# Two mixer stages of a 12-stage network: an attention head's scores in one step of TensorE, the last retention head in the banks of the other retention heads, and the steps placed anew

## The chip, the cores and the metric

The kernel runs on one core of a Trainium2 chip. The metric is the device time of one execution in microseconds (us). TensorE is called PE in the profile, with PEld for its weight loads; VectorE is DVE, ScalarE is ACT, GpSimd is POOL, and SP issues most of the DMAs.

## The reference, cut to what matters

Twelve stages work on 272 tokens (16 meta tokens and 256 others; later 256) of width 1024. Two of them are mixers: a projection into seven parts, four heads of retention, four heads of differential attention, and a projection out.

```python
D_MODEL, SEQ, N_META, CHUNK = 1024, 256, 16, 128
# per layer l of two:
h = h + 0.5 * swiglu(rmsnorm(h, ffn1_norm[l]), ...)
proj = rmsnorm(h, mix_norm[l]) @ w_in[l]            # 1024 x 3584: rq rk rv rg dq dk dv
# retention, per head (4 heads of 128):
scores = einsum('bhnid,bhnjd->bhnij', qc, kc) * decay_intra
o = o_intra + o_cross
o = (o - mean(o)) * rsqrt(var(o) + EPS) * gn_w
y_ret = silu(g) * o
# differential attention, per head (4 heads, two maps m = 0, 1 of 64 dims each):
s = einsum('bhmid,bhmjd->bhmij', qb, k[:n_keys]) * scale      # causal, blocks of 128 queries
p = softmax(where(allowed, s, -1e30))
a = p[:, :, 0] - lam * p[:, :, 1]
o = a @ v;  y_diff = o * rsqrt(mean(o * o) + EPS) * subln_w * (1 - lambda_init)
h = h + concat([y_ret, y_diff]) @ w_out[l]
h = h + 0.5 * swiglu(rmsnorm(h, ffn2_norm[l]), ...)
```

The blocks of queries are padded in front: 16 queries (the meta tokens) with 16 keys, 128 queries with 144 keys, 128 queries with 272 keys. The second mixer makes outputs for the last 256 tokens only, so it has no block of 16 queries. After the two layers come eight more stages of another network (five more feed-forward stages, a convolution and a dilated attention) that the change does not touch.

## The kernel before, in words

Every stage is a chain of matrix products with the weights as the stationary operand. A weight piece of 8 x 128 x 128 numbers is loaded by SP, and split into a high part (ACT, L775) and a low part (DVE, L1092), into a ring of seven places. A *tile* is one product of a piece with the activations: 8 chunks of the contraction times three matmuls (L1600, L1601, L1602: high x high, high x low, low x high) into one PSUM bank.

A mixer has 28 input tiles in the order of `MIX_TILES` (numbered k = 0 to 27 by `T0[s] + k`), and then 8 output tiles. Input tiles 12 to 27 take turns in two PSUM banks only, 0 and 1, so that tile k waits until DVE has read tile k-2. The output tiles start with one run of four tiles side by side: 32 *turns* of three matmuls each, in the order `OUT_ORDER` of the contraction, so that the attention heads' results are needed first (turns 0, 4, 8, 12) and the retention heads' from turn 16 on.

Between these dense matmuls stand the *steps* of the heads. The order is written out by hand in two tables. `MIX_STEPS` has entries k: (step, head, part). PE does a step within tile k+1, ahead of its chunk number `part`. ACT, DVE and POOL do what they have of the step just after their own work on tile k: ahead of the weight pieces that they split there when it is listed in `SOON`, otherwise behind them. `OUT_STEPS` does the same for turns of the first output run. Each engine does its instructions in this order and waits in place, with semaphores.

The steps of an attention head: D1 scores of the first blocks and their softmax; D2 values turned by token; D3 scores and softmax of the last block (it writes over the first ones in the same SBUF tile, and so waits for T0 ahead of its last operation); T0 and D4 the transposes of the probabilities (T0 first blocks, D4 last block), which ACT copies; O1 values times probabilities (PE L1725 to L1727) and its squares (ACT L941); O2 mean of squares (PE L1735), the root (ACT L812, L814, L816 behind a table load L764 where another table is in), the scaling (DVE L1127, L1348, L1352) and the high and low parts of the result (ACT L948, POOL L683).

The steps of a retention head: R1 values by token (PE L1718, ACT copy L934); R2 scores (PE L1786 to L1788) and decay (DVE L1368); R3 values times scores (PE L1729 to L1731) and squares (ACT L941); R4 mean, root and scaling like O2; R5 the gate (DVE L1375, ACT L948, POOL). The gate itself is the SiLU of tiles 24 to 27 (DVE L1313, then ACT L986), which needs another table of ACT than the root and the exponential.

PSUM banks: 0 and 1 the tiles, 2 and 3 retention heads 0 to 2, 4 and 5 the attention scores of the two maps, 6 and 7 the attention heads' other products, and, before the change, retention head 3 after attention head 3.

## Time and profile before

| | us |
|---|---|
| median of 3 runs (lowest, highest) | 2203.55 (2203.38, 2203.67) |
| the profiled execution's own time | 2201.74 |
| its span, first to last instruction | 2199.9 |
| PE matmul busy in the span | 2178.9 (99%) |
| DVE busy | 1574.4 (72%) |
| ACT busy | 1218.6 (55%) |
| granted clock of TensorE, mean | 0.999 |

The first mixer's scores lie from 226 to 306 us of the span, the second mixer's from 766 to 843 us. A busy matmul record is about 0.29 us long while the next one starts 0.125 us after it, since they overlap in the array. So the spacing of starts tells the cost, not the length of a record. A number in brackets at a row's end is the idle time of the engine before it and what ended it.

### The profile page before, as it was taken

The page shows a single profiled execution, that of the slowest core. Times are in us where ns is not written, and L with a number is a line of the kernel's source. Part 1 is how long each engine was busy: PE and PEld are TensorE (multiplying, and loading weights), DVE is VectorE, ACT ScalarE, POOL GpSimd, SP SyncE. Part 2 cuts the span into 40 slices and gives each one's busy share as a digit, 9 for nine tenths or more (in the row PEclk, how much of TensorE's full clock was granted, in tenths as well). Part 3 has the DMA queues.
Part 4 walks back from the last instruction along what each step waited for, and adds up shares of the span by engine and source line. Part 5 has one row for each costly group of instructions (what it writes and reads, how often), then busy time and mean ns, then how long its engine had stood idle before and what let it go on. Part 6 is the DMA issues. An engine that isn't in the chain of part 4 may idle for free.

```text
span 2199.9 us, 38557 instructions
## 1 busy us (share of the span) xinstructions
PE 2178.9 (99%) x15552; PEld 2045.7 (93%) x15552; DVE 1574.4 (72%) x2656; ACT 1218.6 (55%) x2020; POOL 434.5 (20%) x468
## 2 busy tenths in 40 slices
PE   9999999999999999999999999999999999999999
PEld 9999999999999999888988999889888899998888
DVE  7655867665665686876696687866775789887863
ACT  6444455444544455665565445655655576675652
POOL 1000522420350141231052000420330000000430
PEclk9999999999999999999999999999999999999999
DMA  9645435975785543665465554755555565573653
GB/s 273 209 159 187 151 118 132 238 181 182 195 209 181 173 149 97 192 210 173 154 226 186 186 188 154 229 177 187 192 187 162 145 195 165 156 219 127 222 179 105
DMA packets 424657, 393.25 MB, mean 179 GB/s; under 512 B 16047, under 2 KB 421423, under 8 KB 424480
## 3 DMA queue, kind: packets, MB, share of 16 engines
q1 hardware_dynamic: 411856, 375.01, 54.7%
q0 software_dynamic: 12336, 15.51, 3.5%
q8 instruction: 124, 2.03, 0.4%
q14 instruction: 53, 0.43, 0.1%
q10 hardware_dynamic: 288, 0.27, 0.0%
HBM read 389.20 MB, written 7.41 MB: 180 GB/s over the span
## 4 chain that ended last, share of the span: by engine, by line
PE 85%; DVE 8%; ACT 3%; DMA 2%; issue 1%; SPq 0%; ACTq 0%; DVEq 0%
PE ps L1602 28%; PE ps L1598 25%; PE ps L1600 15%; PE ps L1601 15%; DVE t L1092 2%; DMA t<-attn_w_qkv 2%; DVE t L1526 1%; DVE t L1127 1%; DVE t L1469 1%; DVE t L1465 1%; DVE t L1479 1%; ACT t L812 1%; ACT t L814 1%; ACT t L816 1%; PE ps L1690 0%
## 5 line engine op out<-in xcount | busy, mean ns | idle before, releaser
L1602 PE MATMUL ps<-t 128*128 128x256 f32 (+1 forms) x5504 | 1563.5, 284 | 0.0
L1602 PEld LDWEIGHTS ps<-t 128*128 128x128 f32 x5504 | 1038.8, 189 | 0.1
L1092 DVE TENSOR_TENSOR t<-t 128x1024 fp32r<-128x1024 f32 (+1 forms) x724 | 875.7, 1226 | 178.3 <-ACT t L775 178.0
L1600 PE MATMUL ps<-t 128*128 128x272 f32 (+1 forms) x3084 | 892.0, 289 | 0.6 <-DVE t L1557 0.6
L1601 PE MATMUL ps<-t 128*128 128x272 f32 (+1 forms) x3084 | 883.2, 286 | 0.0
L775 ACT ACTIVATE t<-t 128x1024 fp32r<-128x1024 f32 (+1 forms) x724 | 732.1, 1030 | 266.8 <-PE ps L1602 237.7
L1598 PE MATMUL ps<-t 128*128 128x512 f32 x2420 | 847.4, 394 | 0.0
L1600 PEld LDWEIGHTS ps<-t 128*128 128x128 f32 x3084 | 582.0, 189 | 7.7 <-issue 2.5
L1601 PEld LDWEIGHTS ps<-t 128*128 128x128 f32 x3084 | 584.2, 189 | 0.9
L1598 PEld LDWEIGHTS ps<-t 128*128 128x128 f32 x2420 | 454.4, 188 | 103.7
L715 POOL TENSOR_TENSOR t<-t 128x256 f32<-128x256 f32 x110 | 100.9, 917 | 737.7 <-ACT t L883 737.7
L873 ACT ACTIVATE t<-ps 128x256 f32<-128x256 f32 x220 | 83.0, 378 | 138.6 <-PE ps L1602 138.3
L738 POOL DMA_DIRECT2D bias_bands<-bias_rows x128 | 104.9, 827 | 216.6 <-PE ps L1602 171.6
L708 POOL TENSOR_TENSOR t<-t 128x256 fp32r<-128x256 f32 x110 | 126.9, 1154 | 9.5 <-ACT t L866 9.5
L788 ACT ACTIVATE t<-t 128x256 fp32r<-128x256 f32 (+1 forms) x96 | 49.9, 531 | 95.6 <-DVE t L1171 84.4
L903 ACT ACTIVATE t<-t 128x272 fp32r<-128x272 f32 x66 | 28.4, 431 | 114.1 <-DVE t L1266 114.0
L1127 DVE SCALAR_TENSOR_TENSOR t<-ps,t 128x512 f32<-128x512 f32 (+2 forms) x52 | 28.7, 552 | 79.3 <-ACT t L816 78.7
L1232 DVE TENSOR_TENSOR t<-ps,t 128x256 f32<-128x256 f32 x110 | 46.7, 424 | 52.2 <-ACT t L873 49.4
L866 ACT ACTIVATE t<-t 128x256 fp32r<-128x256 f32 x110 | 45.4, 413 | 65.4 <-DVE t L1236 65.4
L1225 DVE TENSOR_TENSOR t<-ps,t 128x256 f32<-128x256 f32 x110 | 46.1, 419 | 47.5 <-ACT t L873 47.0
L1236 DVE TENSOR_TENSOR t<-t 128x256 f32<-128x256 f32 x110 | 69.3, 630 | 0.0
L752 POOL DMA_DIRECT2D t<-bias_bands x16 | 8.8, 552 | 285.7 <-DVE t L1483 226.6
(193 smaller groups left out, 1537.9 us busy)
## 6 DMA issues: line engine op xcount, KB each, us to landing
t<-ffn_w_in SPq DMA_DIRECT2D x88, 1024.0 KB, 5.4
t<-ffn_w_gate SPq DMA_DIRECT2D x42, 1024.0 KB, 5.5
t<-ffn_w_up SPq DMA_DIRECT2D x42, 1024.0 KB, 7.4
t<-attn_w_qkv SPq DMA_DIRECT2D x72, 512.0 KB, 5.0
t<-ffn_w_down SPq DMA_DIRECT2D x32, 1024.0 KB, 5.3
t<-ffn_w_out SPq DMA_DIRECT2D x32, 1024.0 KB, 5.2
t<-w_in SPq DMA_DIRECT2D x28, 1024.0 KB, 5.0
t<-ffn_w_down SPq DMA_DIRECT2D x16, 768.0 KB, 4.4
```

Source lines behind the costliest of these rows:

```text
L708: pool.tensor_tensor(a[:, j, 1, 0:SEQ], us[:, j % 2, 0:SEQ], f32(a[:, j, 0, 0:SEQ]), ALU.subtract).then_inc(S["al"], 1)
L715: pool.tensor_tensor(sl[:, j % 2, 0:SEQ], sl[:, j % 2, 0:SEQ], rstd[:, META:T], ALU.mult).then_inc(S["factor"], 1)
L738: pool.dma_start(bands.ap()[n, 64 * r:64 * r + 64, q, c:end].rearrange("i (k j) -> k i j", j=64), bass.AP(scr, n * NSEG * P + seg * P + 63 ...
L775: act.activation(whi[:, plan.place[n], 0:nk, :], raw[:, u % NRAW, 0:nk, half * P:half * P + P], ACT.Copy).then_inc(S["hi"], 1)
L873: act.activation(part[:, m, :], ps[:, plan.bank[t], SEQ:2 * SEQ], ACT.Copy).then_inc(S["part"], 1)
L1092: dve.tensor_tensor(wlo[:, plan.place[n], 0:nk, :], raw[:, u % NRAW, 0:nk, half * P:half * P + P], f32(whi[:, plan.place[n], 0:nk, :]), AL ...
L1127: dve.scalar_tensor_tensor(s, ms, EPS, s, ALU.add, ALU.mult).then_inc(S[sem], 1)
L1236: dve.tensor_tensor(us[:, i, 0:N], us[:, i, 0:N], sl[:, i, 0:N], ALU.mult).then_inc(S["prod"], 1)
L1598: pe.matmul(ps[:, r.banks[j], :].rearrange("p (m n) -> p m n", m=2), hi, both(k), start=i == 0, stop=False)
L1600: pe.matmul(o, hi, xhi, start=i == 0, stop=False)
L1601: pe.matmul(o, hi, xlo, start=False, stop=False)
L1602: ins = pe.matmul(o, lo, xhi, start=False, stop=i == r.nk - 1)
```

## The change

The scores of all blocks of a head are now one step (D1), into other columns of the same two banks (`SCORES`), and each uses 128 stationary columns, where the block of 16 queries had 16. D3 has no matmul left. Retention head 3 has banks 2 and 3, as the other retention heads, and follows head 2 there; its values take slot 0 of the SBUF tile of values. Tiles 12 and 13 (`dq` 2, `dk` 2) change places. The two tables of steps are written anew, `SOON` as well.

```diff
 MIX_STEPS = {
-    4: [("D1", 0, 0)], 6: [("D2", 0, 0)], 8: [("T0", 0, 0), ("D3", 0, 0)], 10: [("D4", 0, 0), ("D1", 1, 0)],
-    11: [("D2", 1, 0), ("O1", 0, 0)], 12: [("O2", 0, 0), ("R1", 0, 0), ("R2", 0, 5)],
-    13: [("T0", 1, 0), ("D3", 1, 0)], 15: [("D4", 1, 0), ("R3", 0, 0), ("D1", 2, 3)],
...
-    23: [("O2", 2, 0), ("R1", 2, 0), ("D3", 3, 4)], 24: [("T0", 3, 0), ("R2", 2, 4)], 25: [("R5", 0, 0)],
-    26: [("D4", 3, 0), ("R3", 2, 0), ("R5", 1, 0)], 27: [("O1", 3, 0), ("O2", 3, 0), ("R4", 2, 0), ("R5", 2, 0)]}
+    4: [("D1", 0, 1)], 6: [("D2", 0, 0)], 7: [("D3", 0, 0), ("T0", 0, 7)],
+    10: [("D4", 0, 0), ("D1", 1, 0), ("O1", 0, 4)], 11: [("D2", 1, 0), ("O2", 0, 2)],
+    12: [("R1", 0, 0), ("R2", 0, 6), ("T0", 1, 7)], 13: [("D3", 1, 0)],
...
+    23: [("O2", 2, 0), ("R1", 2, 0), ("D3", 3, 4)], 24: [("T0", 3, 0), ("R2", 2, 2)],
+    25: [("R5", 0, 0), ("R5", 1, 5)], 26: [("R3", 2, 0), ("R4", 2, 1), ("D4", 3, 4)],
+    27: [("O1", 3, 0), ("R2", 3, 0), ("O2", 3, 0), ("R1", 3, 0)]}
 
 SOON = {
-    ("D2", 1), ("D3", 1), ("D4", 3), ("O1", 3), ("O2", 0), ("R2", 1)}
+    ("D2", 1), ("O1", 3), ("O2", 0), ("R3", 2)}
 
 OUT_STEPS = {
-    4: [("R2", 3), ("R1", 3)], 12: [("R3", 3)], 14: [("R4", 3)], 16: [("R5", 3)]}
+    4: [("R5", 2)], 12: [("R3", 3)], 14: [("R4", 3)], 16: [("R5", 3)]}
...
-                def scores(i, group):
+                def scores(i):
...
-                    if group:
-                        w.wait_ge(S["dmax"], blocks(l, i, 0, len(groups(l)[0]) - 1))
-                    elif i:
+                    if i:
                         w.wait_ge(S["dmax"], blocks(l, i - 1, 1, 0))
...
-                    for a0, z in groups(l)[group]:
+                    for a0, z in groups(l)[0] + groups(l)[1]:
                         for m in range(2):
-                            ins = pe.matmul(ps[0:z - a0, 4 + m, COL[a0]:COL[a0] + z], qk[64 * m:64 * m + 64, qi, a0:z],
+                            ins = pe.matmul(ps[:, 4 + m, SCORES[a0]:SCORES[a0] + z], qk[64 * m:64 * m + 64, qi, a0:a0 + P],
                                             qk[64 * m:64 * m + 64, ki, 0:z], start=True, stop=True)
```

PE within tile 11 of the first mixer (after tile 10), before: the transposes D4 of head 0, then D1 of head 1, which is the blocks of 16 and of 128 queries for two maps.

```order
L1602 MATMUL ps<-t 128x272
L1702 MATMUL ps<-t 128x128
L1704 MATMUL ps<-t 128x128
L1706 MATMUL ps<-t 128x128
L1690 MATMUL ps<-t 16x16 x2
L1690 MATMUL ps<-t 128x144 x2
L1600 MATMUL ps<-t 128x272
```

The same place now (L1707, L1709, L1711 are the transposes, L1695 the scores, L1605 to L1607 a tile's matmuls):

```order
L1607 MATMUL ps<-t 128x272
L1707 MATMUL ps<-t 128x128
L1709 MATMUL ps<-t 128x128
L1711 MATMUL ps<-t 128x128
L1695 MATMUL ps<-t 128x16 x2
L1695 MATMUL ps<-t 128x144 x2
L1695 MATMUL ps<-t 128x272 x2
L1605 MATMUL ps<-t 128x272
```

The third block's scores have moved here from a step of their own three tiles later, and the first block's have 128 rows instead of 16.

PE behind tile 27 of the first mixer, before: O1 of head 3, then two means (O2 of head 3, R4 of retention head 2), then the output run.

```order
L1602 MATMUL ps<-t 128x272
L1725 MATMUL ps<-t 128x272
L1726 MATMUL ps<-t 128x256
L1727 MATMUL ps<-t 128x128
L1735 MATMUL ps<-t 128x272 x2
L1600 MATMUL ps<-t 128x272
```

The same place now (L1730 to L1732 are O1, L1787 to L1789 R2, L1740 the mean, L1723 R1):

```order
L1607 MATMUL ps<-t 128x272
L1730 MATMUL ps<-t 128x272
L1731 MATMUL ps<-t 128x256
L1732 MATMUL ps<-t 128x128
L1787 MATMUL ps<-t 128x272
L1788 MATMUL ps<-t 128x144
L1789 MATMUL ps<-t 128x16
L1740 MATMUL ps<-t 128x272
L1723 MATMUL ps<-t 128x128 x3
L1605 MATMUL ps<-t 128x272
```

R2 and R1 of retention head 3 have moved here from turn 4 of the output run, and the mean of retention head 2 has gone ahead, into tile 27.

ACT at the end of the first mixer's input tiles, before, from the SiLU of tile 26 to the root of attention head 3 (L986 SiLU, L961 and L964 the copies of D4, L775 a weight piece, L941 squares, L948 a result's high part, L764 a table load, L812 to L816 the root):

```order
L986 ACTIVATE t<-t 128x272
L961 ACTIVATE t<-ps 128x384
L964 ACTIVATE t<-ps 16x272
L775 ACTIVATE t<-t 128x1024
L941 ACTIVATE t<-ps 128x272
L948 ACTIVATE t<-t 128x272
L986 ACTIVATE t<-t 128x272
L941 ACTIVATE t<-ps 128x272
L775 ACTIVATE t<-t 128x1024
L764 ACT_TABLE_LOAD
L812 ACTIVATE t<-ps,t 128x272
```

The same now, every line number 7 higher:

```order
L993 ACTIVATE t<-t 128x272
L948 ACTIVATE t<-ps 128x272
L782 ACTIVATE t<-t 128x1024
L771 ACT_TABLE_LOAD
L819 ACTIVATE t<-ps,t 128x272
...
L968 ACTIVATE t<-ps 128x384
L971 ACTIVATE t<-ps 16x272
L993 ACT_TABLE_LOAD
L993 ACTIVATE t<-t 128x272
L948 ACTIVATE t<-ps 128x272
L782 ACTIVATE t<-t 128x1024
L771 ACT_TABLE_LOAD
```

The root of retention head 2 now lies between the SiLUs of tiles 26 and 27, with a table load on either side of it, and the copies of D4 have moved behind it.

## Rows read from the trace of the kernel before

**Rows 1.** The page: busy time by engine, and the chain that ended last
```profile
PE 2178.9 (99%) x15552; PEld 2045.7 (93%) x15552; DVE 1574.4 (72%) x2656; ACT 1218.6 (55%) x2020; POOL 434.5 (20%) x468
PE 85%; DVE 8%; ACT 3%; DMA 2%; issue 1%; SPq 0%; ACTq 0%; DVEq 0%
```

**Rows 2.** Waits of PE: engine, line, releaser: us in total, times, longest
```profile
PE ps L1786 <- DVE t L1127: 3.0, 2, 1.5
PE ps L1729 <- ACT t L934: 1.6, 2, 0.8
```

**Rows 3.** Timeline of PE around three score steps: start us, us, what
```profile
225.40 0.29 PE L1602 MATMUL ps<-t 128*128 128x272 f32 x1
225.62 0.66 PE L1690 MATMUL ps<-t 64*16 64x16 f32 x8
...
226.44 0.29 PE L1601 MATMUL ps<-t 128*128 128x272 f32 x1
...
305.14 0.29 PE L1602 MATMUL ps<-t 128*128 128x272 f32 x1
...
306.25 0.29 PE L1601 MATMUL ps<-t 128*128 128x272 f32 x1
...
765.70 0.29 PE L1602 MATMUL ps<-t 128*128 128x272 f32 x1
...
766.59 0.29 PE L1601 MATMUL ps<-t 128*128 128x272 f32 x1
```

**Rows 4.** The scores' weight loads: duration ns min/median/max, first and last start, forms
```profile
L1690 PEld LDWEIGHTS ps<-t x80: 88/183/186, 225.6 to 842.8; 64*128 64x128 f32 x64, 64*16 64x16 f32 x16
```

**Rows 5.** Timeline of PE where it waits in the first mixer, and tile 26's end
```profile
246.47 0.33 PE L1702 MATMUL ps<-t 128*128 128x128 f32 x1 [0.42 <-DVE t L1339]
...
314.79 0.29 PE L1602 MATMUL ps<-t 128*128 128x272 f32 x1
...
320.95 1.18 PE L1735 MATMUL ps<-t 128*128 128x272 f32 x4 [0.49 <-ACT t L941]
...
325.09 0.72 PE L1786 MATMUL ps<-t 128*128 128x272 f32 x2 [1.45 <-DVE t L1127]
...
330.83 0.70 PE L1729 MATMUL ps<-t 128*128 128x272 f32 x2 [0.78 <-ACT t L934]
```

**Rows 6.** Timeline of ACT in the first mixer
```profile
252.31 0.47 ACT L934 ACTIVATE t<-ps 128x384 f32<-128x384 f32 x1
...
315.59 0.43 ACT L986 ACTIVATE t<-t 128x272 f32<-128x272 f32 x1 [0.73 <-DVE t L1313]
...
316.30 0.37 ACT L964 ACTIVATE t<-ps 16x272 f32<-16x272 f32 x1
...
320.79 1.05 ACT L775 ACTIVATE t<-t 128x1024 fp32r<-128x1024 f32 x1
321.86 1.28 ACT L764 ACT_TABLE_LOAD   x1
323.15 0.49 ACT L812 ACTIVATE t<-ps,t 128x272 f32<-128x272 f32 x1
...
326.08 0.43 ACT L948 ACTIVATE t<-t 128x272 fp32r<-128x272 f32 x1 [1.52 <-DVE t L1352]
...
330.22 0.47 ACT L934 ACTIVATE t<-ps 128x384 f32<-128x384 f32 x1
```

**Rows 7.** Timeline of DVE at the end of the first mixer, last row of the second
```profile
313.96 0.43 DVE L1375 TENSOR_TENSOR t<-t 128x272 f32<-128x272 f32 x1
315.12 0.44 DVE L1313 TENSOR_TENSOR t<-ps,t 128x272 f32<-128x272 f32 x1 [0.72 <-PE ps L1602]
...
324.60 0.44 DVE L1127 SCALAR_TENSOR_TENSOR t<-ps,t 128x272 f32<-128x272 f32 x1 [3.63 <-ACT t L816]
...
851.89 0.42 DVE L1313 TENSOR_TENSOR t<-ps,t 128x256 f32<-128x256 f32 x1 [0.29 <-PE ps L1602]
```

**Rows 8.** The page: costliest groups, the splitting of weight pieces on DVE
```profile
L1092 DVE TENSOR_TENSOR t<-t 128x1024 fp32r<-128x1024 f32 (+1 forms) x724 | 875.7, 1226 | 178.3 <-ACT t L775 178.0
```

More of the change, by code:

```diff
@@ L929, in by_token @@
                 def by_token(kind, i, bank):
-                    o, back = ps[:, bank, :], 2 if kind == "d" else 1
+                    o = ps[:, bank, :]
                     w.wait_ge(*of_head("tm", l, kind, i))
-                    if i >= back:
-                        w.wait_ge(*of_head("mixv", l, kind, i - back))
-                    act.activation(vk[:, i % 2 if kind == "d" else 2, :, :], o[:, 0:3 * P].rearrange(
+                    if (kind, i) in VALUES_BEFORE:
+                        w.wait_ge(*of_head("mixv", l, *VALUES_BEFORE[kind, i]))
+                    act.activation(vk[:, VALUES[kind, i], :, :], o[:, 0:3 * P].rearrange(
                         "p (k n) -> p k n", k=3), ACT.Copy).then_inc(S["vk_" + kind], 1)
@@ L971, in step @@
                     elif what == "R1":
[L972 removed]
+                        by_token("r", i, 2)
                     elif what == "R3":
[L974 removed]
+                        squared("r", i, 1, 2)
                     elif what == "R4":
[L976 removed]
+                        rooted("r", i, 1, 3)
                     elif what == "R5":
@@ L1321, in softmax @@
                             dve.tensor_tensor_reduce(
-                                out=sm[0:r, m, c], in0=ps[0:r, 4 + m, c], in1=mk, scale=1.0, scalar=-3.0e38,
+                                out=sm[0:r, m, c], in0=ps[0:r, 4 + m, SCORES[a0]:SCORES[a0] + z], in1=mk, scale=1.0, scalar=-3.0e38,
                                 op0=ALU.add, op1=ALU.max, accum_out=st[0:r, v + m:v + m + 1]).then_inc(S["dve"], 1)
@@ L1363, in step @@
                     elif what == "R2":
-                        other = 3 if lane else 7
                         w.wait_ge(S["rsc"], 4 * l + i + 1)
@@ L1721, in mix_values @@
                 def mix_values(kind, i, lane, bank):
-                    aT, v, o, a0 = lanes[lane][0], vk[:, i % 2 if kind == "d" else 2, :, :], ps[:, bank, :], META - cq
+                    aT, v, o, a0 = lanes[lane][0], vk[:, VALUES[kind, i], :, :], ps[:, bank, :], META - cq
                     w.wait_ge(*of_head("vk", l, kind, i))
@@ L1751, in step @@
                 def step(what, i):
-                    lane = 1 if i < 3 else 0
-                    bank, other = (2, 3) if lane else (6, 7)
                     if what == "D1":
-                        scores(i, 0)
+                        scores(i)
                     elif what == "D2":
@@ L1761, in step @@
                         turn(i, 0)
-                    elif what == "D3":
-                        scores(i, 1)
                     elif what == "D4":
@@ L1776, in step @@
                             w.wait_ge(S["evac"], T0[s] + 12)
-                        by_token("r", i, bank)
+                        by_token("r", i, 2)
                     elif what == "R2":
@@ L1785, in step @@
                         q, k = qk[:, i, :], qk[:, 4 + i, :]
-                        pe.matmul(ps[:, other, cq:T], k[:, 0:P], q[:, cq:T], start=True, stop=True)
-                        pe.matmul(ps[:, other, T:2 * T - P], k[:, P:2 * P], q[:, P:T], start=True, stop=True)
-                        pe.matmul(ps[:, other, 2 * T - P:NDEC], k[:, T - P:T], q[:, 2 * P:T], start=True,
+                        pe.matmul(ps[:, 3, cq:T], k[:, 0:P], q[:, cq:T], start=True, stop=True)
+                        pe.matmul(ps[:, 3, T:2 * T - P], k[:, P:2 * P], q[:, P:T], start=True, stop=True)
+                        pe.matmul(ps[:, 3, 2 * T - P:NDEC], k[:, T - P:T], q[:, 2 * P:T], start=True,
                                   stop=True).then_inc(S["rsc"], 1)
@@ L1791, in step @@
                         w.wait_ge(S["rdec"], 4 * l + i + 1)
-                        mix_values("r", i, lane, bank)
+                        mix_values("r", i, 1, 2)
                     elif what == "R4":
-                        mean("r", i, lane, other)
+                        mean("r", i, 1, 3)
                 project(runs[0], normed(s, 6))
```

23 lines of the change are left out of this document (11 added, 12 removed), and 8 rows, old and new, of tables (MIX_STEPS, MIX_TILES).

## The prediction

> **What bounds the kernel now.** I read the page's busy times and its chain first. PE is busy 99% of the span and makes 85% of the chain [rows 1]. So the time is the number of PE's instructions times their spacing, plus the few places where PE stands still. A change can pay only by taking spacing away from PE or by ending such a stop. I then read the waits of PE, line by line. In the mixers the two long ones come twice each, once per mixer: 3.0 us on the DVE operation L1127, and 1.6 us on the ACT copy L934 [rows 2]. The timeline of PE shows where they are in the first mixer: at the very end of its input tiles and in the first output run, 0.49, 1.45 and 0.78 us of idle time, and one of 0.42 us early on [rows 5]. The second mixer has the three late ones in the same form (3.0 = 1.45 + 1.5, 1.6 = 0.8 + 0.8) [rows 2]. Last I followed ACT and DVE through the same window, since they release PE there [rows 6, 7].
>
> A wait costs more than its idle time, because the array has to fill again. In the late window of the first mixer PE goes from tile 26's last matmul at 314.79 to the start of R3 of retention head 3 at 330.83, which is 16.04 us [rows 5]. The work of PE in between is one tile (3.0 us), twelve turns of three matmuls at 0.125 us (4.5 us) and eight steps of about 5.0 us together (each product runs as two passes, and a pass of 272 columns takes 0.23 us: the four of L1735 in rows 5 take 1.18 us, less the 0.27 that the last record outlasts its turn), 12.5 us. So 3.5 us are lost in that window, against 2.7 us of idle time shown.
>
> **The scores in one step.** A step's price is the stretch from the last dense matmul ahead of it to the second one behind it, less the 0.25 us that two dense matmuls take anyway. For the blocks of 16 and 128 queries that is 226.44 - 225.40 - 0.25 = 0.79 us, for the last block 306.25 - 305.14 - 0.25 = 0.86 us [rows 3], 1.65 us a head. In the second mixer the first step has only one block and costs 766.59 - 765.70 - 0.25 = 0.64 us [rows 3], so 1.50 us a head. The matmuls are as many after the change as before. What goes is one entry and one exit of the group, where PE changes between matmuls of 64 rows and of 128 rows. The gap ahead of the step is 225.62 - 225.40 = 0.22 us instead of 0.125, and the way back costs about as much again, so 0.2 us a head. Against it stands the first mixer's 16-query block, which now loads 128 stationary columns: 0.183 instead of 0.088 us a load [rows 4]. The two maps' loads run side by side in their halves of the rows, and of the 0.1 us in either pass I take less than half as exposed, 0.08 us a head. So 4 x 0.12 + 4 x 0.20 = 1.3 us less; bounds 0.6 (twice the load's price and half the saving) and 1.8.
>
> The Trainium skill ("TensorE: Matmul & The Clock Gate", section on LDWEIGHTS) says that a weight load takes its number of columns divided by 1.2 ns, whatever the rows. By it the load of 128 columns is 93 ns longer than that of 16, the rows show 95 (0.183 - 0.088), so they agree; exposed in full in both passes it would be 0.19 us a head, and the saving of the first mixer nil (0.4 us less in the sum).
>
> **The early wait.** The 0.42 us of [rows 5] at 246.47 is D4 of head 0, which waits for the softmax of the last block on DVE. DVE does that block's softmax one tile earlier now (k = 7 instead of 8), and PE's D4 stays behind tile 10. A tile is 3.0 us, so the wait ends: 0.5 us less with the refill, once.
>
> **New waits in the middle.** O2 of head 0 comes in tile 12, 0.75 us behind D2 of head 1, and both use bank 7. PE cannot write the mean until ACT has copied D2's result. ACT did that copy at 252.31, right behind its exponentials of head 1 [rows 6], and these stay where they are, since DVE's backlog sets them. PE is at that mean at about 252.8: D4 at 246.0 without its wait, then D4 0.3, the scores 1.5, O1 1.1, a tile 3.0, D2 0.3 and six matmuls 0.75 us. The copy (0.47 us) ends at about 253.2, with the square of O1 now in front of it. So 0.5 us more in the first mixer. In the second, where the softmax has one block less, I take 0.1. Bounds 0 and 1.2 together. D3 of head 1 is no longer in SOON, so its softmax on DVE stands behind a weight piece, 1.23 us on the mean [rows 8], and D4 of head 1 behind it starts about 0.2 us late. Near tile 24 the scores of the last block of head 3 no longer hold PE back by 0.86 us, while DVE works as late as before, so tile 26 finds its bank read 0.1 to 0.2 us late. I take 0.7 us for these, both mixers; bounds 0 and 2.
>
> **The late window, first mixer.** I count from E, the start of tile 26's last matmul (314.79 before). Before, the SiLU of tile 26 is at E + 0.8 [rows 6], and DVE had 0.72 us to spare ahead of it [rows 7]. Now DVE has R5 of retention head 1 in front (0.43 us [rows 7]) and PE is some 0.8 us earlier against DVE, so the SiLU starts at E + 1.2 to 1.3. From there ACT's row is: SiLU and squares of retention head 2 to 2.0; PE's mean waits for them (it could start at 1.4, so 0.6 us is lost); a weight piece, 1.05 us, to 3.0; a table load, 1.28 us, to 4.3; the root, 324.60 - 323.15 = 1.45 us, to 5.75; the two copies of D4, 0.37 us each, to 6.5 [rows 6, 7]. PE is ready for O1 of head 3 at 5.5 and waits for these copies: 1.0 us lost. Then comes a second table load to 7.8, SiLU and squares of head 3 to 8.5, and PE fills that time with O1 and R2 of retention head 3, so its mean waits almost not at all. Then a piece to 9.5, the third load to 10.8, the root to 12.2, three DVE operations in 326.08 - 324.60 = 1.48 us to 13.7, the high part L948 to 14.0 and the copy L934 with its release, 330.83 - 330.22 = 0.61 us [rows 5, 6]: R3 starts at E + 14.6. Before it was E + 16.04. So the window gives 1.4 us. PE's own work in it would have been done at 12.5, so it still stands still for 2.1 us, in other places: a mean, O1, and R3.
>
> The second mixer has 256 columns for 272 in these rows, so PE's work is some 0.45 us shorter, and with the same waits [rows 2] its window is 15.6 us before. ACT's and DVE's operations are shorter too (0.42 for 0.44 us), but DVE has only 0.29 us to spare at tile 26 instead of 0.72 [rows 7], so my chain ends at 14.6 us again: 1.0 us. For each window I take bounds of +0.5 and -2.5 us.
>
> What is behind R3 does not change: R4 comes two turns later and its result is needed at turn 28, as before.
>
> **The sum.** -1.3 - 0.5 + 0.6 + 0.7 - 1.4 - 1.0 = -2.9 us. Against the profiled execution's own time of 2201.74 that is 2198.8. That execution is 1.8 us under the median of the runs, 2203.55, so the median after is 2200.6 us (-0.13%). A measurement of this kernel can tell about 0.2%, 4.4 us, from no change; the forecast lies inside.
>
> **The rivals.**
> A: the waits of the late windows go altogether. For it speaks that R2 and R1 now stand between the two steps that waited, and that both have PE work in front. Then, with no new wait in the middle, the windows give 3.5 us each: -1.3 - 0.5 - 7.0 = -8.8, 2194.8 us. Against it speaks that ACT's chain from tile 26's SiLU to the copy L934 is 14.6 us long by its own durations, three table loads of 1.28 us included, and PE's work only 12.5.
> B: the windows give nothing, since ACT's chain is as long as the old one: two added loads (2.6 us) eat what R2, R1 and the earlier root save. -1.3 - 0.5 + 1.3 = -0.5, 2203.0 us.
> C, slower than before: DVE's backlog reaches PE. D3 of head 1 stands behind a piece, R5 of retention head 1 ahead of tile 26's reading, and the tiles have two banks only. If at two places in each mixer PE waits for one piece copy and one reading of a tile, 1.23 + 0.44 = 1.7 us [rows 7, 8], the sum is -2.9 - 0.7 + 6.8 = +3.2, 2206.8 us. It decides from the point where DVE reads a tile over 3 us after its end: then the tile after next stands. Against it: DVE is busy 72% [rows 1] and had 0.72 us to spare at tile 26.
> D: a switch of tables costs more than the load. The row says that Ln starts at 323.15, where the load ends at 323.14 [rows 6], so nothing is seen behind it. If 1.4 us of draining came with each of the two added switches, both windows would be 17.4 us long, 1.4 and 1.8 us more than before: -1.3 - 0.5 + 1.3 + 3.2 = +2.7, 2206.3 us.
> The Trainium skill ("ScalarE: Activation LUTs", section on what ACT_TABLE_LOAD costs) puts 1.38 us of draining to every switch, 2.66 us in all; this is the rule of D, and the trace so far does not bear it out.
>
> **How the numbers follow.** The forecast 0.60, with a range of its own of 2198.6 to 2202.4. A 0.13, B 0.16, C 0.08, D 0.03. Faster by over 0.2% means under 2199.1: A and a good quarter of the forecast, 0.28. Slower by over 0.2% means over 2208.0: the far half of C and D, 0.05. Within: 0.67. The range that holds it 8 times in 10 reaches toward A to 2197.3 and toward C to 2204.0.
>
> **What would show it.** Right: in PE's waits of the new profile L1787 (R2) has left the list, and O1 of head 3 waits for the copy of D4, about 0.9 us in each mixer; R3 waits for the copy of R1, 0.4 us; R3 of retention head 3 starts 14.6 us after tile 26's last matmul; a score step costs 1.5 us (first mixer) and 1.3 (second); D4 of head 0 no longer waits; ACT shows three table loads of 1.28 us in the window. Wrong: waits of PE on a tile's bank (on DVE's reading or rotation), a gap behind the loads on ACT, or a window that is as long as before.

## The result, and the profile after

The changed kernel takes 2197.81 us (median of 15 runs, 2196.00 to 2199.65), the kernel before beside it 2201.85 us (15 runs, 2199.92 to 2205.07). The medians differ by 4.0 us, which is 0.18% (their quotient is 0.9982). The ratio of the runs, as it was recorded with its interval, is 0.9979, 95% interval 0.9972 to 0.9986: faster by about 0.2%, at the limit that I had named, and clear of no change. The same kernel measured once more, beside runs of its own of the kernel before, gave 0.9974 (0.9964 to 0.9983). The likeliest case of the prediction, no change that can be told, did not come; its sum of -2.9 us was too small.

The page of the changed kernel, answering to [rows 1], has PE's busy time 5.7 us lower and the same chain:

```profile
PE 2173.2 (99%) x15552; PEld 2042.2 (93%) x15552; DVE 1577.3 (72%) x2656; ACT 1223.6 (56%) x2024; POOL 439.7 (20%) x468
PE 85%; DVE 8%; ACT 3%; DMA 2%; issue 1%; SPq 0%; ACTq 0%; DVEq 0%
```

Its span is 2196.2 us, that of before 2199.9. Where the 3.7 us went is read from PE's timeline with two marks in each mixer: the norm's mean ahead of tile 4 (L1620, now L1625) and the mean of R4 of retention head 3 (L1735, now L1740). Between these marks lies all that the change moves on PE; I call it the stretch. Before:

```profile
214.53 0.62 PE L1620 MATMUL ps<-t 128*128 128x272 f32 x2
...
332.59 0.39 PE L1735 MATMUL ps<-t 128*128 128x272 f32 x1
...
755.04 0.39 PE L1620 MATMUL ps<-t 128*128 128x272 f32 x1
...
868.84 0.59 PE L1735 MATMUL ps<-t 128*128 128x256 f32 x2
```

And after:

```profile
216.31 0.62 PE L1625 MATMUL ps<-t 128*128 128x272 f32 x2
...
331.66 0.62 PE L1740 MATMUL ps<-t 128*128 128x272 f32 x2
...
754.11 0.39 PE L1625 MATMUL ps<-t 128*128 128x272 f32 x1
...
865.63 0.38 PE L1740 MATMUL ps<-t 128*128 128x256 f32 x1
```

The stretches fall from 118.06 to 115.35 us and from 113.80 to 111.52 us, together 5.0 us. From the first one's end to the second one's start it is 422.45 us in both kernels, and behind the second one 1331.1 us before and 1330.5 after. What is left is the beginning, 214.53 against 216.31: two waits for the first weights are 4.4 us instead of 0.6 in this execution. In the other profiled executions the first mark falls at 214.2 to 216.0 us and the part behind the second stretch takes 1330.0 to 1334.1 us whatever the kernel. So neither is an effect of the change: the beginning hides 1.8 us of the gain in this one profile, and the end adds 0.6. To the end belongs a fall of TensorE's clock far behind the mixers: in the profile of before it was granted at one half from 1757.8 to 1761.2 us, in that of the changed kernel this doesn't come. This is why single runs here are read by their stretches. The two executions of the changed kernel agree in them within 0.02 us (115.35 and 111.52 in one, 115.33 and 111.52 in the other).

PE's waits, answering to [rows 2] (engine, line, releaser: us in total, times, longest):

```profile
PE ps L1605 <- DVE t L1562: 4.4, 2, 3.3
...
PE ps L1730 <- ACT t L971: 1.4, 2, 0.8
PE ps L1740 <- ACT t L948: 0.6, 2, 0.4
PE ps L1740 <- ACT t L941: 0.5, 1, 0.5
PE ps L1734 <- ACT t L941: 0.5, 2, 0.3
```

R2 (L1787 now, 3.0 us before) has left the list. In its place stand O1 of head 3 (L1730), the means (L1740) and R3 (L1734), all short. The rows of these waits in PE's timeline, answering to [rows 5]; the mean that waits 0.53 is O2 of head 0, and the two rows without a bracket in the list are the last matmuls of tile 26 in either mixer:

```profile
254.91 0.73 PE L1740 MATMUL ps<-t 128*128 128x272 f32 x2 [0.53 <-ACT t L941]
...
315.62 0.30 PE L1607 MATMUL ps<-t 128*128 128x272 f32 x1
...
317.47 0.73 PE L1740 MATMUL ps<-t 128*128 128x272 f32 x2 [0.25 <-ACT t L948]
...
321.79 0.73 PE L1730 MATMUL ps<-t 128*128 128x272 f32 x2 [0.63 <-ACT t L971]
...
329.91 0.70 PE L1734 MATMUL ps<-t 128*128 128x272 f32 x2 [0.18 <-ACT t L941]
...
849.76 0.28 PE L1607 MATMUL ps<-t 128*128 128x256 f32 x1
...
863.94 0.45 PE L1734 MATMUL ps<-t 128*128 128x256 f32 x1 [0.34 <-ACT t L941]
```

The late windows, from tile 26's last matmul to R3 of retention head 3, are 329.91 - 315.62 = 14.29 us and 863.94 - 849.76 = 14.18 us; before they were 16.04 and 15.58. ACT's row through the first window, answering to [rows 6]:

```profile
316.70 0.43 ACT L993 ACTIVATE t<-t 128x272 f32<-128x272 f32 x1
...
318.38 1.28 ACT L771 ACT_TABLE_LOAD   x1
319.68 0.49 ACT L819 ACTIVATE t<-ps,t 128x272 f32<-128x272 f32 x1
...
321.37 0.37 ACT L971 ACTIVATE t<-ps 16x272 f32<-16x272 f32 x1
321.75 1.28 ACT L993 ACT_TABLE_LOAD   x1
323.05 0.43 ACT L993 ACTIVATE t<-t 128x272 f32<-128x272 f32 x1
...
324.72 1.28 ACT L771 ACT_TABLE_LOAD   x1
326.02 0.49 ACT L819 ACTIVATE t<-ps,t 128x272 f32<-128x272 f32 x1
```

There are the three loads of 1.28 us, and each function starts 0.01 to 0.02 us behind the load's end (318.38 + 1.28 = 319.66, Ln at 319.68). The draining of rival D isn't seen: 1.38 us a switch by the Trainium skill ("ScalarE: Activation LUTs", what ACT_TABLE_LOAD costs), nothing here.

The score steps, answering to [rows 3]:

```profile
227.56 0.29 PE L1607 MATMUL ps<-t 128*128 128x272 f32 x1
227.78 1.20 PE L1695 MATMUL ps<-t 64*128 64x16 f32 x12
...
229.13 0.29 PE L1606 MATMUL ps<-t 128*128 128x272 f32 x1
...
765.15 0.29 PE L1607 MATMUL ps<-t 128*128 128x272 f32 x1
...
766.50 0.29 PE L1606 MATMUL ps<-t 128*128 128x272 f32 x1
```

By the measure of the prediction a head costs 229.13 - 227.56 - 0.25 = 1.32 us in the first mixer and 766.50 - 765.15 - 0.25 = 1.10 us in the second. Forecast were 1.5 and 1.3.

### The profile page after: what moved, and what is told of

The parts are those of the page before. It is cut to its first block, busy times and chain, and to the rows that moved or that the text cites. A ratio compares the mean times of both kernels' runs of the same rounds, so it can differ in the third digit from the quotient of the medians.

```text
span 2196.2 us, 38563 instructions
## 1 busy us (share of the span) xinstructions
PE 2173.2 (99%) x15552; PEld 2042.2 (93%) x15552; DVE 1577.3 (72%) x2656; ACT 1223.6 (56%) x2024; POOL 439.7 (20%) x468
## 4 chain that ended last, share of the span: by engine, by line
PE 85%; DVE 8%; ACT 3%; DMA 2%; issue 1%; SPq 0%; ACTq 0%; DVEq 0%
PE ps L1607 28%; PE ps L1603 25%; PE ps L1605 15%; PE ps L1606 15%; DVE t L1099 2%; DMA t<-attn_w_qkv 2%; DVE t L1531 1%; DVE t L1134 1%; DVE t L1474 1%; DVE t L1470 1%; DVE t L1484 1%; ACT t L819 1%; ACT t L821 1%; ACT t L823 1%; ACT t L782 0%
## 5 line engine op out<-in xcount | busy, mean ns | idle before, releaser
L1607 PE MATMUL ps<-t 128*128 128x256 f32 (+1 forms) x5504 | 1562.3, 284 | 0.0
L1607 PEld LDWEIGHTS ps<-t 128*128 128x128 f32 x5504 | 1037.7, 189 | 0.1
L1605 PE MATMUL ps<-t 128*128 128x272 f32 (+1 forms) x3084 | 890.8, 289 | 4.4 <-DVE t L1562 4.4
L1605 PEld LDWEIGHTS ps<-t 128*128 128x128 f32 x3084 | 580.8, 188 | 10.4 <-issue 6.3
```

Source lines behind the costliest of these rows:

```text
L1605: pe.matmul(o, hi, xhi, start=i == 0, stop=False)
L1607: ins = pe.matmul(o, lo, xhi, start=False, stop=i == r.nk - 1)
```

## The experiments

All lengths are of one profiled execution each; "window" is the late window, and the stretches are the marks above.

| kernel | stretch 1 | stretch 2 | window 1 | window 2 |
|---|---|---|---|---|
| before | 118.06 | 113.80 | 16.04 | 15.58 |
| changed | 115.35 | 111.52 | 14.29 | 14.18 |
| changed, once more (a2_after) | 115.33 | 111.52 | 14.29 | 14.20 |
| e1_split | 116.58 | 112.13 | 14.07 | 13.84 |
| e2_merge | 117.25 | 112.66 | 16.06 | 15.60 |
| e3_narrow | 115.27 | 112.21 | 14.30 | 14.19 |
| e4_double | 116.58 | 113.39 | 14.30 | 14.21 |
| e8_window | 116.32 | 112.03 | 14.05 | 13.82 |
| e5_soon | 116.22 | 112.92 | 15.16 | 14.99 |
| e6_gate | 114.76 | 111.34 | 13.78 | 13.48 |
| e7_parts | 115.23 | 112.02 | 13.77 | 13.49 |
| e9_log | 114.03 | 109.98 | 13.04 | 12.73 |
| e10_dve | 115.72 | 112.05 | 14.27 | 14.19 |
| e11_decay | 118.21 | 114.82 | 13.03 | 12.73 |

**The price of a score step.** Four kernels ask it.

The changed kernel with the scores in two steps again (e1_split):

```diff
-                    for a0, z in groups(l)[0] + groups(l)[1]:
+                    for a0, z in groups(l)[group]:
...
+                    elif what == "D3":
+                        scores(i, 1)
```

> The changed kernel with the scores of a head's last block in a step of their own again (at the places where D3 stands in the table: parts 0, 0, 0 and 4 behind tiles 7, 13, 19 and 23), everything else as in the changed kernel. Measured by the stretch of PE from the norm's mean (ahead of tile 4) to the mean R4 of retention head 3, which is 118.06 us in the first mixer and 113.80 in the second before the change, 115.35 and 111.52 after it. Theory 1 (a pass in the middle of a long score step has its weight load behind the pass ahead of it, so that joining saves load time): the steps cost 0.79 to 0.9 and 0.86 us again, the stretches are 1.3 and 1.6 us longer, 116.7 and 113.1. Theory 2 (joining saves one entry and one exit only, 0.2 us a head, and the rest of the gain came from elsewhere): the stretches are 0.8 us longer each, 116.1 and 112.3.

The second of the two steps in PE's timeline:

```profile
235.83 0.29 PE L1607 MATMUL ps<-t 128*128 128x272 f32 x1
236.05 0.73 PE L1696 MATMUL ps<-t 64*128 64x272 f32 x4
...
236.94 0.29 PE L1606 MATMUL ps<-t 128*128 128x272 f32 x1
```

It costs 236.94 - 235.83 - 0.25 = 0.86 us, the first 0.87, together 1.73 where the joined step costs 1.32: 0.40 us a head. In the second mixer it is 0.65 + 0.85 against 1.10, the same 0.40. The single starts of the passes tell which places make it. A pass of 272 columns is followed by the next pass 0.22 us later when it stands within the group, but by 0.33 us when it is a step's first pass. The last pass of the 144-column block is followed at once (0.12 us) when another block comes behind it, but only after 0.21 us at a step's end. The way in costs 0.22 us where dense matmuls follow each other at 0.125, and the first dense matmul behind a step has 0.23 us to the next. These are four places of 0.1 us each for one seam. The stretches grow by 1.23 and 0.61 us, less than the 4 x 0.40 that PE's work grows by. In the first mixer that is near Theory 1 (116.7 us), in the second below even Theory 2 (112.3). The rest can be followed from tile to tile in PE's starts. In the changed kernel PE comes early at some places and loses times that are mostly too short for the list of waits: in the second mixer 0.24 us each in the tiles that begin with D4 of head 1 and T0 of head 3, 0.18 ahead of tile 26, and 0.36 at the mean of the late window. With the scores split PE is later by as much, and these 1.0 us are gone; in the first mixer they are 0.13, 0.14 and 0.23.

The kernel before with the joined scores alone (e2_merge):

```diff
-                        scores(i, 0)
+                        scores(i)
...
-                    elif what == "D3":
-                        scores(i, 1)
```

> The kernel before with only the scores joined in one step (at D1's places); table of steps, banks and order of tiles as before. Theory 1: a step costs 1.33 us in the first mixer and 1.10 in the second, the stretches of PE are 118.06 - 1.3 = 116.8 and 113.80 - 1.6 = 112.2 us, with the waits of the late window as before (0.49, 1.45, 0.78 us) and D4 of head 0 still waiting 0.4 us. Theory 2: 117.3 and 113.0. If joining the scores shifted the late window as well, R3 of retention head 3 would not start 16.0 us after tile 26's last matmul.

The steps cost 1.33 and 1.10 us, as in the changed kernel, and the windows stay at 16.06 and 15.60. The stretches fall by 0.81 and 1.14 us only, of 1.3 and 1.6 that PE saves: the steps have the cost of Theory 1, the first stretch is that of Theory 2, the second lies between the two. In the first mixer 0.34 of the difference stands ahead of D4 of head 0, whose wait grows from 0.42 to 0.76 us, as DVE's softmax is no earlier, and 0.15 at T0 of head 3; in the second mixer 0.25 stands at T0 of head 3 and 0.2 ahead of tile 26. So joining the scores takes 2.9 us of work off PE, and by either experiment 1.8 to 2.0 us of it reach the stretches.

The 16-query block with 16 stationary columns instead of 128 (e3_narrow), and the last block computed twice (e4_double):

```diff
-    ins = pe.matmul(ps[:, 4 + m, ...], qk[64 * m:64 * m + 64, qi, a0:a0 + P],
+    ins = pe.matmul(ps[0:z - a0, 4 + m, ...], qk[64 * m:64 * m + 64, qi, a0:z],
```

> The changed kernel with 16 instead of 128 stationary columns and rows in the first block's scores (first mixer only). If the wider load is exposed, the two pairs of passes of this block take 0.04 and 0.11 us instead of 0.13 and 0.11, the step 0.08 us less, 1.24 us, and the first mixer's stretch 115.0 us; if it lies behind other work, the step stays at 1.33 us and the stretch at 115.35. The second mixer is the control: 111.5 us in both.

```diff
-                    for a0, z in groups(l)[0] + groups(l)[1]:
+                    for a0, z in groups(l)[0] + groups(l)[1] + groups(l)[1]:
```

> The changed kernel with the last block's scores computed twice in the same step (the same product into the same place), which shows what one more block costs inside the group. Theory 1: two passes of 272 columns with their loads hidden, 2 x 0.225 = 0.45 us a head, steps of 1.77 and 1.55 us, each stretch 1.8 us longer: 117.15 and 113.3. If every pass pays its load (0.1 us), as it does in a step of one block: 0.65 us a head, steps of 1.98 and 1.75 us, 117.95 and 114.1.

The narrow block makes the step 1.25 us: the wide load costs 0.08 us a head, as forecast. The stretch falls by 0.08 us only, since waits take the rest back (ahead of O2 of head 0 it is 0.67 instead of 0.53 us). The second mixer has no such block and was the control; its stretch grew by 0.7 all the same, since 0.49 us of wait came up ahead of O2 of head 0 that the changed kernel didn't have there. This wait comes and goes in the second mixer, where all these kernels have the same steps: e3, e5 and e6 have it (0.43 to 0.49 us), e4, e9, e10 and both runs of the changed kernel don't. It makes the stretches of the second mixer uncertain by some 0.6 us. The doubled block in PE's timeline:

```profile
225.43 0.29 PE L1607 MATMUL ps<-t 128*128 128x272 f32 x1
225.65 1.66 PE L1695 MATMUL ps<-t 64*128 64x16 f32 x16
...
227.47 0.29 PE L1606 MATMUL ps<-t 128*128 128x272 f32 x1
```

227.47 - 225.43 - 0.25 = 1.79 us, 0.46 more, for two more passes of 272 columns in either map. The stretches grow by 1.23 and 1.87 us; of the first mixer's 4 x 0.46 us the wait ahead of O2 of head 0 gives back 0.53, as it is gone there. So within a group a pass costs its columns (0.23 us), the load lies behind the pass ahead of it, and the two maps run side by side. The Trainium skill says the same in general ("TensorE: Matmul & The Clock Gate", what each phase is for: the next load is pulled ahead of running matmuls if their row groups don't conflict or it goes to the background weight buffer); the trace shows where in this kernel passes get longer, at the change between 64 and 128 rows. Whether it is an exposed load there, no run shows.

**The late window by itself.** The kernel before with the end of each mixer as in the changed kernel (e8_window), together with the banks of retention head 3 and the entries of R3 of retention head 2 and D4 of head 3 in `SOON`. The scores are in two steps, but the block of 16 queries keeps its 128 stationary columns:

```diff
-    25: [("R5", 0, 0)],
-    26: [("D4", 3, 0), ("R3", 2, 0), ("R5", 1, 0)], 27: [("O1", 3, 0), ("O2", 3, 0), ("R4", 2, 0), ("R5", 2, 0)]}
+    25: [("R5", 0, 0), ("R5", 1, 5)], 26: [("R3", 2, 0), ("R4", 2, 1), ("D4", 3, 4)],
+    27: [("O1", 3, 0), ("R2", 3, 0), ("O2", 3, 0), ("R1", 3, 0)]}
...
-    4: [("R2", 3), ("R1", 3)], 12: [("R3", 3)], 14: [("R4", 3)], 16: [("R5", 3)]}
+    4: [("R5", 2)], 12: [("R3", 3)], 14: [("R4", 3)], 16: [("R5", 3)]}
```

> Only the end of each mixer is as in the changed kernel: the last retention head in banks 2 and 3, the steps of tiles 25 to 27 and the four steps behind the tiles of the changed kernel; scores in two steps and all steps of tiles 4 to 24 as before. Theory (the late window gains by itself, independent of the joined scores): from tile 26's last matmul to the step R3 of retention head 3 14.1 us in the first mixer and 13.8 in the second, as the kernel with split scores (e1_split) had it, instead of 16.0 and 15.6; the mixers' stretches 118.05 - 1.97 = 116.1 and 113.80 - 1.75 = 112.05 us, the whole some 3.7 us below the kernel before, up to 2 us of it hidden by the start of the kernel in one profiled run. Rival (the window gains only because the joined scores bring PE there earlier): windows within 0.3 of 16.04 and 15.58, stretches as before.

Windows 14.05 and 13.82, which is 1.99 and 1.76 us less, and stretches -1.74 and -1.77 us, as forecast within 0.25; the 0.26 us between window and stretch in the first mixer are the wide loads. The window's gain doesn't need the joined scores; it is even 0.23 and 0.36 us larger without them.

**What sets the window.** First only the order of ACT's copies (e5_soon):

```diff
-    ("D2", 1), ("O1", 3), ("O2", 0), ("R3", 2)}
+    ("D2", 1), ("O1", 3), ("O2", 0), ("R3", 2), ("R4", 2), ("D4", 3)}
```

> The changed kernel with two of ACT's steps placed otherwise in the late window: R4 of retention head 2 (root) ahead of tile 27's copies instead of behind them, and D4 of head 3 likewise, so that ACT gives O1 of head 3 its input sooner. Theory 1 (the window's length is set by the chain squares, table load, SiLU, table load, logarithm on ACT, which goes on whatever the order of the copies): the wait ahead of O1 of head 3 (0.63 and 0.77 us) is gone, but the wait comes back ahead of the mean of O2 of head 3, 0.6 to 0.9 us, and the window stays at 14.3 and 14.2 us within 0.2. Rival 2 (the wait at O1 is the cost itself): the window is 0.6 to 0.8 us shorter in both mixers, 13.7 and 13.4.

Neither came. In the first mixer the wait at O1 of head 3 stayed at 0.47 us, one of 0.86 us arose behind it, and the windows grew by 0.87 and 0.81. ACT's row, and PE's mean in the second fence:

```profile
315.71 0.38 ACT L948 ACTIVATE t<-ps 128x272 f32<-128x272 f32 x1
316.89 1.28 ACT L771 ACT_TABLE_LOAD   x1 [0.81 <-PE ps L1740]
...
322.61 0.43 ACT L993 ACTIVATE t<-t 128x272 f32<-128x272 f32 x1
```

```profile
323.37 0.72 PE L1740 MATMUL ps<-t 128*128 128x272 f32 x2 [0.86 <-ACT t L948]
```

In the changed kernel the piece's copy (1.05 us) filled the time in which ACT waits for PE's mean. Taken out of that gap it left 0.81 us of idle time, for the table load stands behind the wait, and the copy itself now stood in the chain ahead of tile 27's SiLU: that begins 8.30 us behind tile 26's end instead of 7.43. That is the 0.87 us. So the chain is the cause that Theory 1 named, but "whatever the order of the copies" was wrong: the piece's copy is free in the gap and costs its length outside it.

Then one pair of table loads less (e6_gate): tile 27's SiLU goes behind the root of O2 of head 3, and the logarithm's table is loaded behind R3's squares of retention head 3.

```diff
                         squared("r", i, 1, 2)
+                        if i == 3:
+                            log_exp()
...
                         rooted("d", i, 0, 7)
+                        if i == 3:
+                            gate(27, 3)
```

> As e5_soon, and the SiLU of tile 27's gate is moved behind the root of O2 of head 3 on ACT, and the table for the logarithm is loaded right behind R3's squares of retention head 3. One pair of 1.28 us table loads thereby leaves the chain inside the window. Theory 1 (the chain of table loads sets the window): the waits ahead of O1 and O2 of head 3 go, window 13.1 us in the first mixer and 12.9 in the second (PE's own work there 12.5 us and 0.4 to 0.6 of waits left). Rival 2 (DVE's steps or PE's queue set it): the window is over 13.8 in both, and the waits have other releasers, DVE's rows.

Windows 13.78 and 13.48: 1.4 and 1.5 us less than e5_soon. The root of O2 of head 3 begins 8.80 us behind tile 26's end instead of 11.27 (322.80 - 314.00, and 325.58 - 314.31 in e5_soon), and with that PE's waits at the mean of O2 (0.86 and 0.83 us) and at R3 (0.18 and 0.34) are gone. The saving is these waits with their refill, not the length of the table load, though the two are near each other. The windows are still 0.6 us longer than I had written, because the wait at O1 of head 3 was still there (0.47 and 0.57 us). Behind it stands the 0.80 us for which ACT waits ahead of the first table load. So the table was loaded ahead of that wait as well (e9_log):

```diff
-                        if i == 3:
+                        if i >= 2:
                             log_exp()
```

> As e6_gate, and the table for the logarithm is loaded behind R3's squares of retention head 2 as well, while ACT waits for PE's mean, instead of behind that wait. In e6_gate the load began 1.18 us behind the squares' start, when the mean had come (gap of 804 ns), so that the chain root, D4's copies, O1 of head 3 began 0.8 to 1.1 us later than it had to. Theory 1 (that chain on ACT is what PE waits for at O1 of head 3, 0.47 and 0.57 us): the wait is gone or under 0.1 us, windows 13.3 us in the first mixer and 12.9 in the second, 0.5 us below e6_gate in each and 1.0 and 1.3 below the changed kernel; the whole 1.5 to 2.5 us below the changed kernel, ratio to the kernel before 0.997. Rival 2 (another wait takes its place at once: R1 of head 3 or the main matmuls of the projection): windows of 13.7 and 13.4 as e6_gate had them.

PE and ACT in its first window:

```profile
313.54 0.30 PE L1614 MATMUL ps<-t 128*128 128x272 f32 x1
...
315.37 0.72 PE L1747 MATMUL ps<-t 128*128 128x272 f32 x2 [0.24 <-ACT t L948]
...
326.58 0.62 PE L1741 MATMUL ps<-t 128*128 128x272 f32 x2
```

```profile
315.34 1.28 ACT L771 ACT_TABLE_LOAD   x1
```

The load now lies beside PE's mean, and PE's waits at O1, O2 and R3 are gone; of the window's 13.04 us all but the 0.24 of the mean and its refill is PE's own work. The stretches are 1.3 and 1.5 us below the changed kernel. A quarter of a microsecond of each is given back behind the stretch, where the moved SiLU makes the result of retention head 3 late: from the first stretch's end to the second one's start it is 422.70 us instead of 422.45, and behind the second one PE waits 0.18 us for POOL. Whole executions: 2196.00 us median (6 runs) beside 2197.33 for the changed kernel and 2203.21 for the kernel before on the same chip; ratio to before 0.9966 (0.9952 to 0.9979). Its interval to the kernel before lies clear of one. The median is 1.3 us below the changed kernel's, where I had written 1.5 to 2.5. Against the changed kernel (0.9974, 0.9964 to 0.9983) the intervals overlap, so the whole executions don't show it ahead, only the stretches do.

The changed kernel once more, unaltered, was run beside it (a2_after):

> The changed kernel once more, unaltered, beside e9_log on the same chip, as its measure. All theories: 0.9979 of the kernel before within its interval, stretches 115.35 and 111.52 us within 0.7 (the wait ahead of O2 of head 0 comes and goes), windows 14.3 and 14.2.

Both stretches came back within 0.02 us, and the ratio within its interval.

**Where a wait is worth nothing.** e6_gate with O2 of head 0 and R4 of retention head 2 later within their tiles (e7_parts):

```diff
-    ... 11: [("D2", 1, 0), ("O2", 0, 2)],
+    ... 11: [("D2", 1, 0), ("O2", 0, 6)],
...
-    ... 26: [("R3", 2, 0), ("R4", 2, 1), ("D4", 3, 4)],
+    ... 26: [("R3", 2, 0), ("R4", 2, 2), ("D4", 3, 4)],
```

> As e6_gate, and two steps placed later inside their tiles: O2 of head 0 after six main matmuls of tile 11 instead of two, R4 of retention head 2 after two of tile 26 instead of one. Theory 1 (each of these waits is a step placed ahead of what it needs, and main matmuls can fill it): the 0.53 us ahead of O2 of head 0 in the first mixer and the 0.25 to 0.4 us ahead of R4 go; windows 12.7 and 12.3 us, stretches near 113.0 and 109.6 us against 115.35 and 111.52, the whole about 4 us below the changed kernel, 0.996 of the kernel before. Rival 2 (the waits are passed on to the steps behind): stretches within 0.5 us of those of e6_gate, the whole at most 0.5 us below it.

Rival 2 won, and more than that: both waits went, and both stretches grew, by 0.47 and 0.68 us. In the late window the time saved at the mean came back at once at O1 of head 3, whose wait is 0.85 and 0.92 us instead of 0.47 and 0.57, so the windows stayed at 13.77 and 13.49. The growth is all at D4 of head 1. What DVE did and what PE waited for:

```profile
266.03 0.17 DVE L1343 RECIPROCAL t<-t 128x2 f32<-128x2 f32 x1 [1.19 <-ACT t L932]
...
266.82 0.50 DVE L1353 SCALAR_TENSOR_TENSOR t<-t 128x272 f32<-128x272 f32 x1
```

```profile
267.38 0.33 PE L1714 MATMUL ps<-t 128*128 128x128 f32 x1 [1.10 <-DVE t L1353]
```

D4 of head 1 waits 1.10 us for the softmax on DVE. From its first operation of O2 of head 0 on (256.04) DVE has no pause until the first half of that softmax is done (264.84): three operations of O2, weight pieces, two rotations and the decays between them, another piece, the maxima. Then it waits 1.19 us for ACT's exponentials, which need those maxima, and finishes the softmax. The later mean moved this row back by 0.5 us, and PE, early by as much, stood there for both. The median is 2198.03 us (11 runs) beside 2201.13, ratio 0.9984 (0.9975 to 0.9993).

Is DVE the bound there in the changed kernel too, whose waits of PE list none at D4 of head 1? The decays of retention head 0 done twice (e10_dve):

```diff
+    if i == 0:
+        dve.tensor_tensor(lanes[1][0][:, cq:], ps[:, 3, cq:NDEC], dec[:, i, cq:], ALU.mult).then_inc(S["dve"], 1)
+        w.wait_ge(S["dve"], own.up())
```

> The changed kernel with the decay multiplication of retention head 0 (DVE, 0.59 us) done twice in each mixer. Theory 1 (from the mean of head 0's O2 on to D4 of head 1 DVE's backlog is the bound, with 168 ns of slack ahead of the next tile's eviction in the first mixer and 27 ns in the second): PE waits 0.4 to 0.5 us ahead of D4 of head 1 in the first mixer and 0.6 in the second, and the stretches grow by that. Rival 2 (DVE's work there is hidden, PE is the bound): no wait over 0.1 us and stretches within 0.15 of 115.35 and 111.52.

```profile
267.16 0.33 PE L1710 MATMUL ps<-t 128*128 128x128 f32 x1 [0.28 <-DVE t L1346]
...
803.29 0.33 PE L1710 MATMUL ps<-t 128*128 128x128 f32 x1 [0.56 <-DVE t L1346]
```

The stretches grew by 0.37 and 0.53 us for 0.6 us of added work (the idle time itself, 0.28 us in the first mixer, is less than the 0.4 to 0.5 that I had written). So DVE's row has a quarter of a microsecond of slack there, or less, and of the 0.53 us that PE waits ahead of O2 of head 0 in the changed kernel at least half would come back at D4 of head 1.

Last, e9_log with O2 of head 0 as in e7_parts and the decays behind the softmax (e11_decay):

```diff
-    12: [("R1", 0, 0), ("R2", 0, 6), ("T0", 1, 7)], 13: [("D3", 1, 0)],
+    12: [("R1", 0, 0), ("T0", 1, 7)], 13: [("D3", 1, 0)], 14: [("R2", 0, 0)],
```

> As e9_log, with O2 of head 0 after six main matmuls of tile 11, as in e7_parts, and retention head 0's step R2 two tiles later (tile 14), so that DVE's 0.6 us decay multiplication comes behind the softmax of head 1. In e7_parts the wait saved at O2 of head 0 came back as 1.1 and 1.4 us ahead of D4 of head 1, and D4 began 52.9 us behind the norm's mean. Theory 1 (DVE's row of operations sets D4 of head 1): D4 of head 1 begins 52.3 us behind the norm in the first mixer and the wait ahead of it shrinks to 0.5; the stretch is 0.5 us below the order without this move, the same as or 0.1 us below e9_log. Rival 2 (the wait comes from elsewhere than DVE's row, as from ACT's exponentials alone): D4 of head 1 stays at 52.9 and the wait at 1.1.

The wait ahead of D4 of head 1 shrank to 0.31 us, D4 being 0.4 us earlier behind the norm than in e7_parts: DVE's row sets it. But the decays now stand behind a further weight piece, and R3 of retention head 0 waited for them, which I had not foreseen: the stretches grew by 4.2 and 4.8 us against e9_log, where I had written none. The wait alone is 2.3 us. PE's row, and a table of the time behind it (start:end, us, PE busy, granted clock, DMA share, GB/s):

```profile
269.49 0.72 PE L1741 MATMUL ps<-t 128*128 128x272 f32 x2 [2.29 <-DVE t L1380]
```

```profile
269.50:270.90 1.40, 1.40 (x9) 1.00 0.00 0
270.90:273.00 2.10, 2.10 (x14) 0.52 0.08 7
273.00:274.00 1.00, 1.00 (x8) 0.50 0.78 247
274.00:275.00 1.00, 1.00 (x8) 0.80 1.08 372
```

After the two waits of 0.31 and 2.29 us close together TensorE's clock is granted at one half (1.2 for 2.4 GHz) from about 271.0 to 274.4. Dense matmuls then start every 0.23 us, and the score step costs 2.46 us instead of 1.32, its twelve matmuls falling into that time. The 3.4 us at half the clock cost about 1.7 us. With the refill behind the two waits and 0.4 us in which a tile waits for its bank, less the wait ahead of O2 of head 0 that is gone, that makes the 4.2 us. The second mixer has the same fall from 810.3 to 813.7, behind waits of 0.35 and 2.22 us.

## Why the prediction was wrong, point by point

- **The scores in one step: the mechanism right, the term mis-sized.** This step failed most. Forecast 4 x 0.12 + 4 x 0.20 = 1.3 us; measured 4 x 0.33 + 4 x 0.40 = 2.9. I had counted one way in and one way back as 0.2 us a head. e1_split shows that a seam has four places of 0.1 us: those two, and the first pass behind it (0.33 for 0.22 us) and the last pass ahead of it (0.21 for 0.12). What makes these passes longer, a load that isn't overlapped or something else, no run takes apart. The rows had it: a last block of 0.86 us [rows 3] is more than its two passes of 0.23 us and 0.2 us of seam. I used that number for the whole step and did not ask what it was made of. The other half of the term, 0.08 us for the wide load of the 16-query block, was right (e3_narrow: 1.25 against 1.33). Of the 2.9 us only 1.8 to 2.0 reach the stretches (e1_split, e2_merge); the rest comes back as the new waits below.
- **The late windows: the chain right, its length 0.3 to 0.4 us too long.** Forecast E + 14.6 in both, measured 14.29 and 14.18, so -3.15 us instead of -2.4. My chain had tile 26's SiLU at E + 1.2 to 1.3 (it was 1.08), the piece ended at 3.0 (2.7), and the D4 copies at 6.5 (6.1). The loads and roots were as written; the rest of the difference arose where one operation of ACT follows another at once: the next starts 0.1 us ahead of the record's end (316.70 + 0.43 = 317.13, the squares at 317.04), and I had set them end to end. The waits stood where the prediction put them: a mean (0.25, forecast 0.6), O1 on the D4 copy (0.63, forecast 0.9 to 1.0), R3 on the R1 copy (0.18, forecast 0.4). e5_soon, e6_gate and e9_log show that ACT's chain was indeed the bound.
- **The early wait of D4 of head 0**: gone, 0.6 us against 0.5. e2_merge, which keeps the old place of the softmax, kept it.
- **New waits in the middle**: O2 of head 0 gave +0.79 in the first mixer (0.53 of idle time, and the refill) and +0.1 in the second, forecast 0.5 and 0.1. The prediction's terms for PE's arrival at that mean add up to 252.95, not to its 252.8; on its scale PE came at 252.6 and the mean began at 253.1. D4 of head 1 and T0 of head 3 are together 0.75 us late, forecast 0.7 with the bank of tile 26, which is 0.18 us late in the second mixer and on time in the first; small shifts the other way cancel that.
- **The sum** of these is -2.9 - 0.6 + 0.9 + 0.75 - 3.15 = -5.0 us, the 5.0 of the stretches; mine was -2.9. Of the 2.1 us that were missed, 1.6 are the seam and 0.75 the windows.
- **The forecast of no change** followed from that sum and failed with it: the ratio is 0.21% below one, with an interval clear of it. The median of 2200.6 was besides built on three runs of before at 2203.55, where fifteen gave 2201.85. The time of 2197.81 lies within the stated range, 0.5 us above its low end.
- **The rivals.** A did not come, the windows kept waits of their own; e9_log is nearly A, and what it took was to move ACT's table loads and a SiLU, not steps of PE. B fell (e8_window: the windows alone give 1.74 and 1.77 us of stretch). C fell in the changed kernel. e10_dve shows how near it was: DVE's row has a quarter of a microsecond of room at D4 of head 1 in the first mixer and less in the second. D fell by the rows of ACT above.

What stays open: why the wait ahead of O2 of head 0 is there in some executions of the second mixer and not in others. The medians differ by 4.0 us in the first measurement and by 5.9 in the second, the stretches by 5.0 in either profile; the two ratios' intervals overlap, so no more can be read from that.

## What to carry to other kernels

Price a small group of matmuls by what it pays at its edges and by its body apart, from the starts of single passes: here the edges were 0.4 us of 0.86, and joining two groups takes all of that off PE, not only the two gaps that are in plain sight. Before a wait of PE is removed, look one engine further, for whether the releasing engine's row is full up to the next point where PE needs it; if it is, the wait only moves (e7_parts) and can grow into a slower clock (e11_decay). On an engine with a table to switch, load the table ahead of its next wait and leave work that isn't urgent to fill that wait.

## What the runs showed of the hardware

- Cutting a group of 64-row matmuls in two, with 128-row matmuls between, costs four times 0.1 us (e1_split), and within the group the 0.18 us load of 128 columns is hidden behind a pass of 272 columns.
- Idle time of PE can have a price beyond itself: when it had stood still for 0.31 us and then for 2.29 us, the granted clock was halved for 3.4 us, about 1.7 us more. Waits of 1.45 us (before) and 1.10 us (e7_parts) left it at 1.00. It doesn't follow from the waits alone: far behind the mixers the kernel before, with waits of 1.88, 0.24 and 2.12 us, had the clock halved for 3.4 us, and the changed kernel, with 2.51, 0.25 and 2.12 us in its second execution, kept it at 1.00.
- A table load of ACT takes 1.28 us, and the next function starts 0.01 to 0.02 us after its end. It can be put ahead of a wait: in e9_log it ran from 315.34 us on, while the mean that ACT waits for began on PE at 315.37.
